# Scatter of the expert outputs by a 0/1 permutation in two-part products, and unread products in the matrix engine's gaps

### What does this kernel compute?

```python
def rms_norm(z, g):
    y = zf * lax.rsqrt(jnp.mean(zf * zf, axis=-1, keepdims=True) + EPS)
    return y * g

def even_layer(x, ...):
    p = rms_norm(x, norm_pre_mix) @ w_in                      # RWKV-7 and gMLP
    y = jnp.concatenate([rwkv7_mix(p[..., :A_IN], *rwkv_p), gmlp_mix(p[..., A_IN:], *gmlp_p)], -1) @ w_out
    x = x + rms_norm(y, norm_post_mix)
    return x + rms_norm(swiglu(rms_norm(x, norm_pre_ffn), *ffn_p), norm_post_ffn)

def odd_layer(x, ...):                                        # S5 and Mamba-2 SSD, then the experts
    p = rms_norm(x, norm_pre_mix) @ w_in
    y = jnp.concatenate([s5_mix(p[..., :C_WIDTH], *s5_p), mamba2_mix(p[..., C_WIDTH:], *m2_p)], -1) @ w_out
    x = x + rms_norm(y, norm_post_mix)
    return x + rms_norm(moe_swiglu(rms_norm(x, norm_pre_ffn), *moe_p), norm_post_ffn)

def moe_swiglu(h, w_router, w_gate, w_up, w_down):
    logits = hf @ w_router
    top_vals, top_idx = lax.top_k(logits, 2)
    gates = softmax(top_vals)
    # per expert: the rows of its tokens are gathered, and
    ys = (silu(xb @ w_gate[e]) * (xb @ w_up[e])) @ w_down[e]
    # scattered back, times the gate of the token
    out = zeros.at[slot_tok].add(ys * slot_gate[:, None])
```

### What does the change do?

The scatter's left matrix becomes a 0/1 permutation (`ACT.Sign` of the transposed, gated one), which one fp32r part holds. The gate of each slot is the sum over a row of the transposed tile (`accum_out`) and is multiplied into the expert output when it is evicted: ScalarE writes the high part, VectorE the low part, into `act_parts`. Each float32 scatter product becomes two fp32r products. Besides, `keep_busy` issues float32 products of the identity with constants into a PSUM bank that nobody reads before it is overwritten: 4 and 6 around the first norm, 10 and 4 around the second, 11 and 10 ahead of the third and the fourth, 3, 2 and 3 between the router's products, 7 in the first mixer, and 24, 14 and 22 of 256 columns in the second.

```diff
             split_0 = second.enter_context(nc.sbuf_tensor("split_0", [P, 3, 2, HALF], F32R))
-        sb("work_front", 5120)
+        sb("work_front", 4096)
+        perm_t = parts("perm_t", NC, P)[:, :, :]
+        sb("gate_store", 768)
         act_parts = parts("act_parts", 2, 2, 2, T)
...
         xn_parts_0 = parts("xn_parts_0", 2, KT, T)
...
         perm, perm_gate = e1.take(NC, P), e1.take(NC, P)
-        perm_t = e1.take(NC, P)
         e_silu, e_h = [e1.take(NB) for _ in range(2)], [e1.take(NB) for _ in range(2)]
-        e_y = e1.take(2, NB)
+        gates_t = Region(work_a[:, 4096 + NC * P:]).take(NC, P)
+        slot_gate = Region(work_a[:, 4096 + 2 * NC * P:]).take(1)
+        ey_parts = act_parts.rearrange("p a b i n -> p a (b i n)").rearrange("p a (h n) -> p a h n", h=2)
         g1 = Region(tables[:, 0:8192 - 2048])
...
         logits, beaten, sel, e_exp = (g1.take(NC, NE) for _ in range(4))
...
         eh_turned, ht_hi, ht_lo = sem("expert_h_transposed"), sem("expert_ht_high_ready"), sem("expert_ht_low_ready")
-        ey_ready = sem("expert_y_ready")
+        ey_high, ey_low = sem("expert_y_high_part_ready"), sem("expert_y_low_part_ready")
         comb_done, comb_added = sem("scatter_done"), sem("scatter_added")
...
         out_done = sem("output_written")
...
-        def pe_norm(pe, k):
-
+        def keep_busy(pe, bank, products, cols=NB):
+
+            for _ in range(products):
+                pe.matmul(ps[:, bank, NB - cols:], ident, consts[:, 0:cols], start=True, stop=True)
+
+        def pe_norm(pe, k, before=0, after=0):
+
+            keep_busy(pe, 3, before)
             for c in range(NC):
...
                 for q in range(2):
...
                     last.then_inc(norm_t, 1)
+            keep_busy(pe, 7, after)
...
             pe.wait_ge(s_init, 32)
-            pe_norm(pe, 0)
+            pe_norm(pe, 0, before=4, after=6)
             pe.wait_ge(xp_lo, 4)
...
             for n in range(IN_STEPS):
...
+            keep_busy(pe, 7, 7)
             pe.wait_ge(wide_ready, 1)
...
         def pe_ffn(pe):
-            pe_norm(pe, 1)
+            pe_norm(pe, 1, before=10, after=4)
             pe.wait_ge(xp_lo, 8)
...
             def step(n, r):
...
         def pe_mix1(pe):
-            pe_norm(pe, 2)
+            pe_norm(pe, 2, before=11)
             pe.wait_ge(xn_ready, 12)
...
             def in_job(job):
...
             bu(2)
+            keep_busy(pe, 4, 24, T)
...
             pe.wait_ge(xc_ready, 2)
...
             bu(3)
+            keep_busy(pe, 5, 14, T)
...
             pe.wait_ge(ssd_dve, 3)
...
             s5_y(2)
+            keep_busy(pe, 5, 22, T)
...
             pe.wait_ge(ssd_act, 9)
...
         def pe_moe(pe):
-            pe_norm(pe, 3)
+            pe_norm(pe, 3, before=10)
             for c in range(NC):
...
                 for j in range(KT):
...
+            keep_busy(pe, 7, 3)
             pe.wait_ge(sel_ready, 1)
...
             last.then_inc(routed, 1)
+            keep_busy(pe, 7, 2)
...
                 for h in range(2):
-                    pe.matmul(ps[:, bank + h, :], perm_t[:, c, :], e_y[:, h, :],
-                              start=True, stop=True).then_inc(comb_done, 1)
+                    pe.matmul(ps[:, bank + h, :], perm_t[:, c, :], ey_parts[:, 0, h, :],
+                              start=True, stop=False)
+                    pe.matmul(ps[:, bank + h, :], perm_t[:, c, :], ey_parts[:, 1, h, :],
+                              start=False, stop=True).then_inc(comb_done, 1)
...
                 gather(q, 1 - q)
+            keep_busy(pe, 7, 3)
...
                 pe.wait_ge(xg_lo, item + 1)
...
                     if u == 0:
-                        pe.wait_ge(ey_ready, item * 2 + 2)
-                        pe.wait_ge(pgt_copied, item + 1)
+                        pe.wait_ge(ey_low, item * 2 + 2)
+                        pe.wait_ge(pgt_copied, item * 2 + 2)
                         scatter(0, 4)
...
                     if u == 4:
-                        pe.wait_ge(pgt_copied, item + 2)
+                        pe.wait_ge(pgt_copied, item * 2 + 4)
                     if u == 6:
...
                     if u:
...
             n_over = passes(pe, body)
-            pe.wait_ge(ey_ready, n_over * 2 + (NE * 2 + 2))
+            pe.wait_ge(ey_low, n_over * 2 + (NE * 2 + 2))
             scatter(0, 4)
...
                     if n == N_STEPS - 1:
+                        act.wait_ge(pgt_copied, item * 2 + 4)
                         for h in range(2):
-                            act.activation(e_y[:, h, :], ps[:, 6 + h, :], ACT.Copy).then_inc(ey_ready, 1)
+                            act.activation(ey_parts[:, 0, h, :], ps[:, 6 + h, :], ACT.Copy,
+                                           scale=slot_gate).then_inc(ey_high, 1)
                     e_high(act, n + 3, item)
...
                         if n == GATED[u]:
...
                         act.wait_ge(pgt_done, item + 1)
-                        act.activation(perm_t, ps[:, 1, 0:NC * P].rearrange("p (c n) -> p c n", c=NC), ACT.Copy)\
-                            .then_inc(pgt_copied, 1)
+                        turned = ps[:, 1, 0:NC * P].rearrange("p (c n) -> p c n", c=NC)
+                        act.activation(gates_t, turned, ACT.Copy, accum_out=slot_gate).then_inc(pgt_copied, 1)
+                        act.activation(perm_t, turned, ACT.Sign).then_inc(pgt_copied, 1)
                     if n == UPPED[LAST]:
...
             passes(act, body)
...
+            def ey_low_parts(before):
+                for h in range(2):
+                    dve.wait_ge(ey_high, before * 2 + (h + 1))
+                    dve.scalar_tensor_tensor(ey_parts[:, 1, h, :], ps[:, 6 + h, :], slot_gate,
+                                             ey_parts[:, 0, h, :].bitcast(F32), ALU.mult, ALU.subtract)\
+                        .then_inc(ey_low, 1)
+
             def body(item):
...
                     if n == TURN_LAST:
...
                                 .then_inc(h_ready, 1)
+                    if n == N_STEPS - 1:
+                        ey_low_parts(item)
                     e_low(dve, n + 3, item)
...
                         for h in range(2):
...
                         xg_low(item + 1)
-            dve.wait_ge(pgt_copied, 1)
+            dve.wait_ge(pgt_copied, 2)
             n_over = passes(dve, body)
...
                 for h in range(2):
...
             order.then(pool.memset(moe, 0.0))
-            pool.memset(e_y, 0.0).then_inc(ey_ready, 2)
-            pool.memset(perm_t, 0.0).then_inc(pgt_copied, 1)
+            pool.memset(ey_parts.bitcast(F32), 0.0).then_inc(ey_low, 2)
+            pool.memset(perm_t.bitcast(F32), 0.0).then_inc(pgt_copied, 2)
```

### What does the profiler show before the change?

The page is one execution under the profiler, slowest core; times in us unless marked ns, Lnnn a source line. Parts: engine busy times, 40 slices in busy tenths (PEclk is TensorE's granted clock), DMA queues, the critical chain, the costliest instruction groups (busy, mean ns, idle before and its releaser), DMA issues.

```text
span 1685.3 us, 23269 instructions
## 1 busy us (share of the span) xinstructions
PE 1544.9 (92%) x9014; PEld 1283.9 (76%) x9014; DVE 1268.7 (75%) x1041; ACT 938.3 (56%) x726; POOL 142.2 (8%) x91
## 2 busy tenths in 40 slices
PE   6967969999796577999999999999999999999996
PEld 6956659899584346888888888887887887887885
DVE  5684258754358745898898898898898888888887
ACT  4431144333202132677677777777777777777765
POOL 0110049300024200000000000000000000000000
PEclk9966979999897796999999999999999999999999
DMA  9030055555303043999999999999999999999993
GB/s 353 1 113 4 26 211 175 185 189 179 108 1 125 1 154 118 358 376 321 354 377 322 354 373 326 355 370 326 355 372 328 355 369 325 357 369 323 360 368 113
DMA packets 189349, 427.67 MB, mean 254 GB/s; under 512 B 6898, under 2 KB 49010, under 8 KB 174963
## 3 DMA queue, kind: packets, MB, share of 16 engines
q1 hardware_dynamic: 188434, 424.28, 69.9%
q0 software_dynamic: 576, 2.10, 0.4%
q10 hardware_dynamic: 288, 0.59, 0.1%
HBM read 425.89 MB, written 1.05 MB: 253 GB/s over the span
## 4 chain that ended last, share of the span: by engine, by line
PE 88%; DVE 8%; issue 2%; ACT 1%; DMA 0%; DVEq 0%; SPq 0%; ACTq 0%
PE ps L1931 37%; PE ps L1923 18%; PE ps L1193 7%; PE ps L1387 3%; PE ps L445 3%; PE ps L1181 3%; PE ps L535 3%; PE ps L1894 2%; PE ps L1901 2%; PE ps L1908 2%; DVE split L1154 1%; PE ps L543 1%; PE ps L435 1%; PE ps L1415 1%; DVE ring L1627 1%
## 5 line engine op out<-in xcount | busy, mean ns | idle before, releaser
L1813 DVE TENSOR_TENSOR split<-ring,split 128x2048 fp32r<-128x2048 f32 x339 | 775.7, 2291 | 140.4 <-ACT split L1807 139.9
L1807 ACT ACTIVATE split<-ring 128x2048 fp32r<-128x2048 f32 x339 | 649.6, 1919 | 268.0 <-PE ps L1931 167.9
L1931 PE MATMUL ps<-split,xg_parts 128*128 128x512 f32 x2688 | 643.8, 395 | 4.0 <-DVE xg_parts L2087 3.2
L1931 PEld LDWEIGHTS ps<-split,xg_parts 128*128 128x128 f32 x2688 | 501.5, 188 | 116.4 <-issue 14.8
L1923 PE MATMUL ps<-split,ht_parts 128*128 128x512 f32 x1344 | 316.4, 391 | 0.0
L1923 PEld LDWEIGHTS ps<-split,ht_parts 128*128 128x128 f32 x1344 | 250.6, 188 | 51.1
L1154 DVE TENSOR_TENSOR split<-ring,split 128x2048 fp32r<-128x2048 f32 x33 | 96.0, 2914 | 65.5 <-ACT split L1149 65.5
L1193 PE MATMUL ps<-xn_parts,split 128*128 128x256 f32 x1056 | 130.6, 286 | 4.4 <-DVE xn_parts L425 3.7
L1193 PEld LDWEIGHTS ps<-xn_parts,split 128*128 128x128 f32 x1056 | 129.8, 194 | 5.9 <-DVE xn_parts L425 4.1
L1149 ACT ACTIVATE split<-ring 128x2048 fp32r<-128x2048 f32 x33 | 63.2, 1915 | 117.1 <-PE ps L1193 78.9
L1181 PE MATMUL ps<-split,act_parts 128*128 128x512 f32 x264 | 61.9, 390 | 1.2 <-DVE split L1154 1.2
(11 more groups left out here) (387 smaller groups left out, 1254.3 us busy)
## 6 DMA issues: line engine op xcount, KB each, us to landing
ring<-l_moe_w_gate_dram SPq DMA_DIRECT2D x114, 1024.0 KB, 5.1
ring<-l_moe_w_up_dram SPq DMA_DIRECT2D x113, 1024.0 KB, 5.1
ring<-l_moe_w_down_dram SPq DMA_DIRECT2D x112, 1024.0 KB, 5.1
ring<-l_w_in_dram SPq DMA_DIRECT2D x19, 1024.0 KB, 8.7
ring<-l_ffn_w_gate_dram SPq DMA_DIRECT2D x11, 1024.0 KB, 5.0
ring<-l_ffn_w_up_dram SPq DMA_DIRECT2D x11, 1024.0 KB, 5.0
ring<-l_ffn_w_down_dram SPq DMA_DIRECT2D x11, 1024.0 KB, 4.9
ring<-l_w_out_dram SPq DMA_DIRECT2D x4, 2048.0 KB, 11.4
```

The costliest lines, as they stand in the source:

```text
L1807: act.activation(split[:, n % 3, 0, :], raw, ACT.Copy).then_inc(hi_ready, 1)
L1813: dve.tensor_tensor(split[:, n % 3, 1, :], raw, split[:, n % 3, 0, :].bitcast(F32), ALU.subtract).then_inc(lo_ready, 1)
L1931: last = pe.matmul(ps[:, 2 + 2 * (u % 2) + (kind == "up"), :], xg_parts[:, a, 4 * half + j, :], w[:, b, j, :], start=half == j == a == b == 0,
```

### What were the times without the change?

| | |
|---|---|
| time, median of 3 runs | 1686.81 us (1686.28 to 1688.6) |
| profiled execution, its own time | 1687.23 us |
| its span | 1685.3 us |
| mean granted TensorE clock | 0.95 |
| busy: TensorE, VectorE, ScalarE, GpSimd | 92%, 75%, 56%, 8% |
| chain that ended last: TensorE, VectorE, ScalarE | 88%, 8%, 1% |
| one expert pass (846 to 972 us): TensorE, VectorE, ScalarE busy of 126.0 us; clock | 125.89, 109.76, 92.57; 1.00 |
| granted clock in 620 to 640, 640 to 660, 660 to 680 us | 0.75, 0.57, 0.91 |
| idle of TensorE ahead of the transposes of the four norms | 39.8 us, the longest 10.5 |
| idle of TensorE ahead of the products at L1442, L1498, L517 (mixers) | 12.5, 11.2, 6.8 us |

### What was predicted before the run?

TensorE bounds the expert stage (125.89 of 126.0 us busy a pass), and low clock slows products behind gaps. 13 us from the scatter plus 18 us from the gaps make 31 us, so 1656 us, range 1645 to 1670 us.

### Did it help?

Faster: a run takes 1.4% less time than it did.

The changed kernel takes 1664.18 us (1663.52 to 1665.0) against 1687.38 us before: a ratio of 0.9861, 95% interval 0.9848 to 0.9873, or 23.2 us less (1.4%). The profiled execution took 1663.52 us, its span is 1661.6 us in place of 1685.3, and the mean granted clock is 0.974 in place of 0.95. TensorE is busy for 1596.3 us, 51 us more than before, because the unread products count as busy.

A forecast was written before the change was run, and what follows sets the result against it.

The forecast's parts named there:

- The scatter, forecast at 13 us: Expert passes, TensorE-bound: 18 scatters save 0.80 us each, 14.5 us at most; less 1.5 us lost, leaving 13 us.
- The end, forecast as 1.6 us of gain from the last two scatters: Scatters at start and end, two of the 18 counted, each saving 0.80 us; VectorE's evictions expected where it waits anyway.
- The first gather: Gather ahead of the experts: 6.64 us at low clock should shrink as much as the router, by 3.0 us.
- the ranks: Rank products, among the gaps to be kept at full clock by unread products: 1.0 us saved.
- the first expert step: First step of the experts: 7.09 us at low clock should become 5.49 us, saving 1.6 us.
- Second and third norm, 5 us: Second and third norm: unread products in the gaps should give about 5 us together.
- mixers, 4 us: Mixers: unread products should give 4 us, where the path is mostly VectorE's.
- Overruns of unread products: Gaps filled with unread products: overruns cost about 1 us, within the 18 us total for the gaps.
- The router, 3.0 us: Router's 32 records: 6.64 us against 3.68 us for the same shape in the second mixer; 3.0 us saved at full clock.
- the fourth norm's transposes, 1.8 us: Norm's transposes behind 10 us without work: 10 unread products fill 8.6 us, keeping the clock up and saving 1.8 us.

### Why was the prediction right in its time, and where 8 us of it went missing?

The forecast was 1656 us, 31 us less, in a range of 1645 to 1670; the kernel took 1664.18 us against 1687.38, which is 23.2 us less. The direction and the range held, and so did both mechanisms, except that around the fourth norm the unread products (products whose result nobody reads) did not keep the clock up. **The main cause of the gain is two parts of about 12 us each: the scatter in two fp32r products alone made the kernel 12.5 us faster (1675.6 against 1688.1 us), and the unread products alone 14.0 us (1674.06 us); by the spans of the profiled executions these are 12.2 and 11.8 us, and 23.7 with both.** Of the 8 us that are missing, 7.7 lie at the fourth norm and the router; the other misses, told below, cancel in part, and 2.0 of the 23.7 us between the spans, in the first mixer, were luck.

- *The scatter, forecast at 13 us.* Right. The expert passes were bound by TensorE alone (125.89 us busy of 126.0), a chunk's scatter went from 1.72 us to four times 0.23, and a pass became 1.48 us shorter, 11.8 us over eight. The forecast of 0.80 us for each of the 16 scatters inside the loop, 1.6 us a pass, was high by 0.1 us: the transpose that waits for VectorE's additions of the scatter takes 0.70 us in place of 0.47, since the last of them now ends only 0.1 us before it starts (in one pass 792.79 and 792.91 us). VectorE's two evictions, 1.4 us a pass, made TensorE wait nowhere in the loop.
- *The end, forecast as 1.6 us of gain from the last two scatters.* Wrong by 2 us. There TensorE waits 3.55 us for the new evictions, 1.55 before, since VectorE's split of weights that are not used any more stands ahead of them; the clock falls, and the fp32r records take 0.43 us each. The end is 0.5 us longer. The forecast let VectorE's evictions fall where it would wait anyway; in the loop that held, here it did not.
- *The first gather, the ranks (the small products that number each expert's tokens) and the first expert step, forecast at 3.0, 1.0 and 1.6 us.* Close: 6.64 to 3.59 us, 2.31 to 1.01, 7.09 to 5.75.
- *Second and third norm, 5 us; mixers, 4 us.* About right: 4.6 us for the norms with what runs behind them, 2.7 us in the second mixer. In the first mixer the seven unread products made the next product faster (3.78 to 2.05 us), but VectorE sets the end there and nothing came of it. The 2.0 us that the first mixer shows between the two traces are not the change's: with all unread products taken out it showed 2.2 us, and with GpSimd's fills moved, which leaves the code there as it is, none. Overruns of unread products were forecast at 1 us: at the very start four of them took 6.14 us and put the first input product 1.3 us later, but what followed ran faster, and this stretch still ended 0.4 us earlier.
- *The router, 3.0 us, the fourth norm's transposes, 1.8 us, and overruns of 1 us in the whole kernel.* **This is the step that failed.** The forecast took the wait of 10 us ahead of the norm as the only one and left 1.4 us of it unfilled. Once the rest is filled and the transposes of the first chunk run fast, a second wait of 1.2 us opens between the chunks, and the clock fell to 0.50 there, ahead of the router. So the router stayed at 6.63 us; the three unread products behind it ran at half clock, 4.97 us in a gap of 2.6, and put the ranks 2.4 us later; and the second chunk's scaling made the transposes end 0.6 us later than before. The fourth norm with the routing gave 1.1 us ahead of the first step, where 8.8 had been forecast.

That these waits were the reason is shown from both sides. With three short unread products put between the chunks, and one more ahead, the router took 3.74 us and the kernel 1658.78 us. With GpSimd's fills with zero moved ahead of the norm, and no unread product added, the two scalings of the norm, for which TensorE waits, took 0.75 us each in place of 1.52 and 2.38, the router again 3.74 us and the kernel 1659.52 us. Both are 5 to 6 us below the changed kernel by their ratios to the kernel before (0.9824 and 0.9829 against 0.9861), and near the forecast of 1656 us. Both runs shortened the first wait as well as the second (1.44 us to 0.59 and 0.68), so whether one of the two alone would have cost the clock is not shown. The fills are longer in the changed kernel (2.18 us for the expert output's tile, 1.32 before), but their old length was enough: with the unread products alone the waits were 1.44 and 0.60 us, and the clock fell all the same. In the kernel before, too, both scalings took 1.52 us beside the fills; behind a wait of 10 us that did not show.

The Trainium skill, in "GPSIMD Engine Reference", section 1 (Specifications), says that GpSimd's interfaces to SBUF are shared with VectorE, so that they contend when VectorE runs in a two-port mode or reads two SBUF inputs. The scaling reads one SBUF tensor, so this would apply to it in a two-port mode. Its 1.52 and 2.38 us beside the fills, against 0.75 us without them, fit that; which mode it ran in, no run here shows.

What stays open is why the clock held behind the router when the waits were filled, and fell behind it (0.63, then 0.51) when the fills were moved; the routers themselves took 3.74 us in both. Each of the two is one profiled execution; with the fills moved the four times lie between 1656.83 and 1661.1 us, a wider range than any other kernel's here.

### What carries over to other kernels?

After filling a gap to keep TensorE's clock up, read the timeline again up to the next dense work: the faster stage behind the gap can open waits of its own, and two of 1.4 and 1.2 us around a burst of 1.1 us lost here the clock that almost 9 us of unread products had kept. Size fillers for the clock they will run at, as those that run at half clock turn from free into a delay (4.97 us in a gap of 2.6). And look at what GpSimd does beside a short VectorE step that TensorE waits for: fills that could have run some 27 us earlier added 2.4 us to the two scalings there.

### What did the runs show of the hardware that was not expected?

- TensorE's granted clock fell while the engine had no idle time. In the second mixer of the changed kernel 32 records of 8 columns ran in 3.68 us at the full clock and 16 records of 256 columns on 32 rows followed in 1.2 us; behind these the unread products began at half clock, with TensorE busy all along (PE 2.00 us of 2.00):

```profile
504.00:506.00 2.00, 2.00 (x20) 2.00 (x20) 0.00 (x0) 0.00 (x0) 2.00 (x2) 1.00 0.00 0
506.00:508.00 2.00, 2.00 (x21) 1.49 (x21) 1.54 (x4) 0.51 (x2) 1.92 (x2) 0.80 0.39 56
508.00:510.00 2.00, 2.00 (x6) 1.64 (x5) 2.00 (x1) 0.99 (x1) 2.00 (x2) 0.50 0.89 287
```

- At half clock the router's 32 records kept TensorE busy for 6.63 us without the clock coming back; it came back during the unread products behind them (0.50 at 638 us, 0.93 in the next 2 us).
- A VectorE scaling of 128x1024 float32 took 1.52 and 2.38 us beside GpSimd's fills, and 0.75 us without.
